# Two of the four chunks of the modulation product weighed on VectorE and turned by transposes, instead of a product on TensorE

**Profile.** One profiled execution on the slowest core, in us unless ns is written; L12 is line 12 of the kernel. 1 busy time (PEld: TensorE's weight loads), 2 busy tenths in 40 slices (PEclk: granted clock), 3 DMA queues, 4 the chain that ended last, 5 costly groups with the idle time before them and its releaser, 6 DMA issues.

```text
span 951.3 us, 16326 instructions
## 1 busy us (share of the span) xinstructions
PE 927.2 (97%) x5828; PEld 798.7 (84%) x5828; DVE 577.5 (61%) x1269; ACT 446.5 (47%) x804; POOL 51.2 (5%) x75
## 2 busy tenths in 40 slices
PE   7999999999999999999999899999999999999996
PEld 6688888888888888888888689889999999888884
DVE  3445655636736557357374757788888888733325
ACT  7244534435444445363443454655665665523222
POOL 2000000000000000000000001411211111000000
PEclk9999999999999999999999999999999999999998
DMA  9866341443324324334143112367877886432302
GB/s 305 252 184 170 111 133 47 131 133 110 122 76 132 110 69 128 112 110 154 45 133 96 38 53 81 104 155 176 185 184 180 178 196 146 156 110 89 110 1 89
DMA packets 166516, 121.19 MB, mean 127 GB/s; under 512 B 4662, under 2 KB 149198, under 8 KB 166478
## 3 DMA queue, kind: packets, MB, share of 16 engines
q1 hardware_dynamic: 161088, 111.17, 38.9%
q0 software_dynamic: 5184, 9.44, 6.6%
q10 hardware_dynamic: 206, 0.08, 0.0%
HBM read 109.13 MB, written 2.10 MB: 117 GB/s over the span
## 4 chain that ended last, share of the span: by engine, by line
PE 89%; DVE 5%; ACT 2%; POOL 1%; DMA 1%; issue 1%; SPq 1%; DVEq 0%; ACTq 0%
PE bank L778 14%; PE bank L780 13%; PE bank L779 13%; PE bank L983 7%; PE bank L986 7%; PE bank L985 7%; PE bank L1032 4%; PE bank L1033 4%; PE bank L1034 4%; PE bank L860 3%; PE bank L836 3%; PE bank L803 1%; PE bank L796 1%; PE bank L818 1%; PE bank L869 1%; PE bank L871 1%
## 5 line engine op out<-in xcount | busy, mean ns | idle before, releaser
L1379 DVE TENSOR_TENSOR wl<-raw,wh 128x1024 fp32r<-128x1024 f32 (+1 forms) x127 | 150.2, 1183 | 166.2 <-ACT wh L1090 165.6
L778 PE MATMUL bank<-hh,wl 128*128 128x512 f32 x544 | 218.1, 401 | 0.0
L780 PE MATMUL bank<-hl,wh 128*128 128x512 f32 x544 | 212.4, 390 | 0.0
L779 PE MATMUL bank<-hh,wh 128*128 128x512 f32 x544 | 212.0, 390 | 0.0
L1090 ACT ACTIVATE wh<-raw 128x1024 fp32r<-128x1024 f32 (+1 forms) x127 | 130.4, 1028 | 61.4 <-PE bank L1034 50.2
L778 PEld LDWEIGHTS bank<-hh,wl 128*128 128x128 f32 x544 | 102.3, 188 | 23.9 <-issue 3.5
L780 PEld LDWEIGHTS bank<-hl,wh 128*128 128x128 f32 x544 | 102.1, 188 | 22.2
L779 PEld LDWEIGHTS bank<-hh,wh 128*128 128x128 f32 x544 | 102.3, 188 | 19.5
L1161 ACT ACTIVATE probs<-probs,nmax 128x256 f32<-128x256 f32 (+1 forms) x128 | 61.8, 484 | 67.5 <-DVE nmax L1455 67.5
L983 PE MATMUL bank<-th,wl 128*128 128x256 f32 x304 | 86.2, 284 | 1.6 <-ACT p_copy L1247 0.9
L986 PE MATMUL bank<-tl,wh 128*128 128x256 f32 x304 | 86.0, 283 | 0.0
(11 more groups left out here) (220 smaller groups left out, 1609.2 us busy)
## 6 DMA issues: line engine op xcount, KB each, us to landing
raw<-in_attn_w_in SPq DMA_DIRECT2D x72, 512.0 KB, 3.8
ada_raw<-in_w_ada SPq DMA_DIRECT2D x16, 1024.0 KB, 6.1
raw<-in_ffn_w_up SPq DMA_DIRECT2D x25, 512.0 KB, 4.2
sums<-in_ffn_w_up SPq DMA_DIRECT2D x36, 256.0 KB, 3.4
raw<-in_ffn_w_down SPq DMA_DIRECT2D x17, 512.0 KB, 3.3
sums<-raw POOLq DMA_DIRECT2D x27, 256.0 KB, 4.8
ada<-in_w_ada SPq DMA_DIRECT2D x16, 256.0 KB, 6.6
raw<-in_attn_w_out SPq DMA_DIRECT2D x8, 512.0 KB, 3.6
```

Source lines behind the costliest of these rows:

```text
L778: nc.tensor.matmul(bank[:], wl[:, slot, t], xh[:, t], start=(t == 0), stop=False)
L779: nc.tensor.matmul(bank[:], wh[:, slot, t], xh[:, t], start=False, stop=False)
L780: last = nc.tensor.matmul(bank[:], wh[:, slot, t], xl[:, t], start=False, stop=(t == KT - 1))
L1379: nc.vector.tensor_tensor(dst, src, high.bitcast(F32), ALU.subtract).then_inc(done, 1)
```

**Old kernel.**

| what | before |
|---|---|
| median of three runs | 953.76 us |
| the profiled execution: its time, its span | 953.11 us, 951.3 us |
| TensorE (PE) busy over the span | 927.2 us, 97% |
| VectorE (DVE) busy over the span | 577.5 us, 61% |
| ScalarE (ACT) busy over the span | 446.5 us, 47% |
| 35 to 40 us: PE, DVE, ACT busy; granted clock | 5.00, 0.20, 0.60 us; 1.00 |
| 45 to 50 us: PE, DVE, ACT busy; granted clock | 5.00, 1.04, 1.32 us; 1.00 |

**Task.**

```python
cond = jax.nn.silu(c)                                  # 1024
mod = cond @ w_ada[i] + b_ada[i]                       # (1024) @ (1024 x 6144)
sh1, sc1, g1, sh2, sc2, g2 = jnp.split(mod, 6, axis=-1)
h = rms_norm(x, norm_mix[i]) * (1 + sc1) + sh1         # 512 x 1024
y = dilated_mixture_attention(h, attn_w_in[j], attn_w_out[j])   # begins with h @ w_in
x = x + g1 * y
h = rms_norm(x, norm_ffn[i]) * (1 + sc2) + sh2
x = x + g2 * conv_ffn(h, ...)
```

**Modification.** For chunks 2 and 3 the eight products on TensorE, the copy on ScalarE and the four column products are gone. VectorE weighs the eight tiles of `w_ada` by the conditioning, one after the other, and adds them up in `mod_rows`; TensorE turns the sum by four transposes of 128 x 128; VectorE adds up along the free axis what the transposes left in the bank, and goes on as before. The eight steps of chunk 2 follow the low forms of chunk 1; those of chunk 3 stand in two halves around the low forms of chunk 2. On TensorE `turn_chunk` stands where the product of chunk 2 was, and behind the high products of tiles 4 and 5 for chunk 3; a `hold` of 10 becomes one of 8.

```diff
@@ TensorE @@
+            def turn_chunk(c):
+                pe.wait_ge(chunk_step, KT * (c - 1))
+                pe.wait_ge(rows_copied, 2)
+                if c == 3:
+                    pe.wait_ge(chunk_summed, 1)
+                for i in range(NT):
+                    last = nc.tensor.transpose(rows_bank[:, P * i:P * (i + 1)], mod_rows[:, c % 2, P * i:P * (i + 1)], ident[:])
+                last.then_inc(chunk_turned, 1)
...
             start_lows((0, 1), (RING,))
-            start_modulation(2)
+            turn_chunk(2)
             start_highs((2, 3), (RING,))
-            start_lows((2, 3), range(2))
-            start_columns(2)
-            start_lows((2, 3), (2, 3))
-            hold(10)
-            start_modulation(3)
-            start_highs((4, 5), range(2))
-            start_columns(3)
-            start_highs((4, 5), (2, 3))
+            start_lows((2, 3), range(FIRST))
+            hold(8)
+            start_highs((4, 5), range(FIRST))
+            turn_chunk(3)
             start_lows((4, 5), range(FIRST))
             for s in range(FIRST):
                 start_highs((6, 7), (s,))
@@ ScalarE @@
-            copy_rows(2)
             start_high(2)
-            copy_rows(3)
             start_high(3)
@@ VectorE, start_gains(c) for c >= 2 @@
+                    dve.wait_ge(chunk_turned, c - 1)
+                    nc.vector.tensor_reduce(chunk_cols[:, c - 2], rows_bank[:].rearrange("p (t n) -> p t n", n=P), AX.X,
+                                            ALU.add).then_inc(chunk_summed, 1)
@@ VectorE @@
+            def weigh_chunk(c, tiles):
+                for t in tiles:
...
+                    if t == 0:
+                        ins = nc.vector.tensor_scalar(to, ada1_slice(c, t), cond[:, 4, 0:1], None, ALU.mult)
+                    else:
+                        dve.wait_ge(chunk_step, KT * (c - 2) + t)
+                        ins = nc.vector.scalar_tensor_tensor(to, ada1_slice(c, t), cond[:, 4, t:t + 1], to, ALU.mult, ALU.add)
+                    ins.then_inc(chunk_step, 1)
...
             start_gains(1)
             split_qkv(0, 3)
+            start_wide(1)
             start_low(1)
-            for c in (2, 3):
-                start_gains(c)
-                start_low(c)
+            weigh_chunk(2, range(KT))
+            start_gains(2)
+            start_wide(2)
+            weigh_chunk(3, range(4))
+            start_low(2)
+            weigh_chunk(3, range(4, KT))
+            start_gains(3)
+            start_wide(3)
+            start_low(3)
```

More of the change, by code:

```diff
@@ L150, in decoder_layer @@
         mod_rows = tensor(scope_s, "mod_rows", [P, 2, T])
+        chunk_cols = tensor(scope_s, "chunk_cols", [P, 2, NT])
         diag1 = tensor(scope_s, "diag1", [P, T])
@@ L218, in decoder_layer @@
         same_done = sem("same_done")
+        chunk_step, chunk_turned, chunk_summed = sem("chunk_step"), sem("chunk_turned"), sem("chunk_summed")
         h_ready, l_ready = sem("h_ready"), sem("l_ready")
@@ L719, in start_columns @@
                 if c:
-                    pe.wait_ge(mod_step, 2 * c - 1)
+                    pe.wait_ge(mod_step, 1)
                 for i in range(4):
@@ L1101, in copy_rows @@
                 act.wait_ge(rows_done, c + 1)
-                if c >= 2:
-                    act.wait_ge(mod1_done, c - 1)
                 nc.scalar.activation(mod_rows[:, c % 2], rows_bank[:], ACT.Copy).then_inc(rows_copied, 1)
@@ L1389, in start_gains @@
                 lo, hi = ADA1[c]
-                dve.wait_ge(mod1_done, c + 1)
-                dve.wait_ge(start_taken, KT + 2)
-                nc.vector.tensor_tensor(of_tiles(mod, lo, hi), cols_bank[:, 4 * c:4 * (c + 1)].rearrange("p (g t) -> p g t", g=2),
+                if c < 2:
+                    dve.wait_ge(mod1_done, c + 1)
+                    dve.wait_ge(start_taken, KT + 2)
+                    of_chunk = cols_bank[:, 4 * c:4 * (c + 1)]
+                else:
+                    dve.wait_ge(chunk_turned, c - 1)
+                    nc.vector.tensor_reduce(chunk_cols[:, c - 2], rows_bank[:].rearrange("p (t n) -> p t n", n=P), AX.X,
+                                            ALU.add).then_inc(chunk_summed, 1)
+                    dve.wait_ge(chunk_summed, c - 1)
+                    of_chunk = chunk_cols[:, c - 2]
+                nc.vector.tensor_tensor(of_tiles(mod, lo, hi), of_chunk.rearrange("p (g t) -> p g t", g=2),
                                         of_tiles(cols_a, lo, hi), ALU.add).then_inc(mod_step, 1)
@@ L1404, in start_norm, with start_wide @@
                     nc.vector.tensor_tensor(xs[:, t], xT[:, t], spread1[:], ALU.mult).then_inc(xs_done, 1)
-            def start_low(c):
+            def weigh_chunk(c, tiles):
+                for t in tiles:
+                    if t == 0:
+                        dve.wait_ge(mod1_done, c - 1)
+                    if t % 2 == 0:
+                        dve.wait_ge(ada1_in[4 * c + t // 2], 32)
+                    to = mod_rows[:, c % 2]
+                    if t == 0:
+                        ins = nc.vector.tensor_scalar(to, ada1_slice(c, t), cond[:, 4, 0:1], None, ALU.mult)
+                    else:
+                        dve.wait_ge(chunk_step, KT * (c - 2) + t)
+                        ins = nc.vector.scalar_tensor_tensor(to, ada1_slice(c, t), cond[:, 4, t:t + 1], to, ALU.mult, ALU.add)
+                    ins.then_inc(chunk_step, 1)
+            def start_wide(c):
                 for t in range(*ADA1[c]):
@@ L1412, in start_low @@
                                             ).then_inc(xn_done, 1)
+            def start_low(c):
                 for t in range(*ADA1[c]):
@@ L1422, in _ @@
             split_qkv(0, 2)
+            start_wide(0)
             start_low(0)
```

**Forecast.** TensorE, busy without a gap from 25 us on, would wait for VectorE's chained steps: tile 6 1.2 us late, about 0.8 for another stall, plus small crossings, 2.3 us in all. Forecast 956.2 us, range 954.7 to 959.5.

**Effect.** New time over old: 1.0032, so close to no change.

The changed kernel took 957.11 us (median of 11 runs, 955.51 to 958.48), the kernel before 954.22 us beside it (11 runs, 951.63 to 954.69): a ratio of 1.0032, with a 95% interval of 1.0024 to 1.0039. It is slower by 2.9 us.

The account below looks back on a forecast made before the run.

Parts of the forecast that it names:

- slower for this reason: Prologue: VectorE gets sixteen steps that follow one another, and TensorE's in-order transposes wait for them; chance of slower 0.70.
- VectorE's price: Accumulating steps on VectorE: 0.75 us each, as the same operation on the same shape takes elsewhere in the prologue.
- The chain of chunk 2: Eight steps on VectorE, from 35.20 us, after the second pair of low forms, to about 41.2 us.
- The first stand: TensorE ahead of the first transposes: through with earlier work at 37.2 us, it stands for about 4 us.
- The second stand: TensorE, there at about 49 us, stands again for 2 us until VectorE's last four steps end at 51.2.
- a fall of the granted clock: Upward risk: a 4 us stand might lower TensorE's clock; a few microseconds at the lower level cost about 2 more.
- The sum in the prologue: Delay from late forms, a further stall and small crossings between engines: 2.3 us expected.
- The first product on tile 6: Follows tile 6's first high form, forecast at 53.7 us against 52.48 before: 1.2 us late.
- a second stall: First strip, behind tile 6's first product: second high form and low forms, 0.8 to 1.5 us behind, cost about 0.8.
- The late loads: Loads that wait for the last low forms come some 4 us later, leaving them little slack.
- nothing later gives anything back: After the prologue: none of the expected 2.3 us is regained, since TensorE is then busy throughout.

**Why the prediction was right, and where it was off.**

**The main cause: two chains of eight steps on VectorE.** The change took a product of 1.92 us per chunk off TensorE and gave VectorE eight steps that each wait for the one before: 0.48 and 7 x 0.75 us with their crossings, some 6.2 us per chunk. The high and low forms of the next tiles, for which TensorE has to wait, come behind the chain of each chunk. The prediction said slower for this reason, and the runs bear it out: with half of the steps left out (four tiles of `w_ada` in place of eight, in both chunks) the kernel took 951.27 us instead of 957.11, and the prologue, from the first high product of chunk 1 to the first product of strip 4, was 6.04 us shorter, for eight steps worth some 6.5. Keeping TensorE busy in its stand, or drawing due products ahead, gave back half a microsecond of the prologue at most while both chains were there.

**VectorE's price.** It was taken from the same operation elsewhere (0.75 us), and the steps measured 751 ns. The chain of chunk 2 was put at 35.2 to 41.2 us, eight times 0.75 with no crossings, and ran from 35.29 to 41.50: two small errors nearly cancel, since the first step is shorter (0.48 us) and the others start 0.81 us apart. The Trainium skill, in "VectorE: DVE Perf Modes", "The perf-mode tier table (the rule you actually need)", gives fp32 `tensor_scalar` the doubled rate and fp32 `tensor_tensor` the plain one. The trace agrees in the direction, with a factor of 1.6 rather than 2: the first step, with a tile and a scalar, takes 0.48 us, and the seven that also read the sum take 0.75; the accumulating form itself is not in that table.

**Why a product on TensorE was cheap.** Before, the eight products of a chunk were recorded as 16 of some 0.6 us in 32 columns each, 9.6 us in all, which took 1.92 us from the first start to the last end: they start in groups of four within 20 ns, and the groups some 0.43 us apart. The Trainium skill, "TensorE: Matmul & The Clock Gate", "Part 3: Packing small matmuls — row/col tiling", says that narrow products in different strips of the array run side by side; the trace agrees.

**The first stand, predicted at 4 us.** It measured 4.03 us. That by itself was not the loss. With 32 idle transposes in it the kernel took 957.33 us, and with twelve due products drawn ahead of the transposes 956.84 us. TensorE's order decides only where it waits: fill the stand ahead of chunk 2, and another of 2 to 3.4 us opens ahead of chunk 3.

**The second stand, predicted at 2 us, did not take place, and the step that failed is the clock.** The prediction kept a fall of the granted clock out of its sum, as a possibility that would cost some 2 us more. The clock did fall, to 0.50 by the end of the stand of 4 us, and TensorE's eight low products took 3.56 us in place of 2.0. But it cost about 0.5 us and not 2: the slower TensorE reached the transposes of chunk 3 at 52.1 us, when their sum (51.95) was just there, so that the fall used up the slack that the prediction had booked as a second stand. What it did cost is that the four transposes of chunk 2, which are in the chain, took 1.11 us at the lower clock and 0.66 at the full one. With the clock kept up by idle transposes, the prologue was 0.48 us shorter and the second stand was there, 2.08 us. A fall is this cheap only where such slack follows: with the transposes of chunk 2 drawn behind due products the clock fell behind the stand ahead of chunk 3 instead, where no slack is left, and the prologue took 27.78 us, though the last high forms came 0.5 us earlier than in the changed kernel. The Trainium skill, "TensorE: Matmul & The Clock Gate", "What's actually happening", gives the array two levels, 1.2 and 2.4 GHz; the stretches here show both, 0.50 and 1.00.

**The sum in the prologue.** The prediction had 2.3 us, and the prologue measured 2.57 more than before (27.51 and 24.94), but the terms are off in opposite ways. The first product on tile 6 was put 1.2 us late and came 2.07 late, counted from the first high product of chunk 1. In absolute times it came at 54.74 us where 53.7 had been worked out: some 0.3 from the end of the chain, 0.5 from the transposes at the lower clock (1.11 us where 0.60 was put), and the rest small crossings. Behind it 0.8 for a second stall and 0.3 for crossings were added, and 0.50 was measured.

**The late loads, named as a small risk, were a term of their own.** The load of strip 5 stands behind a load that waits for the last low form. ScalarE could start on the strip 4.3 us later, TensorE was only 2.8 us later, and VectorE, with the steps on the next piece of `w_ada` behind it, kept TensorE waiting for the values, 0.86 us in one place. From the first product of strip 4 to the first transposes of the accumulated `w_ada` it took 29.87 us in place of 28.77: 1.10 us more, which the prediction left out of its sum ("little slack"). With strip 5's load drawn ahead, this stretch was back at 28.7 us, and the time was 954.82 us.

**The total is near in part by luck.** It was forecast 2.4 us above the 953.76 known then (956.2), and came out 2.9 above the kernel before that ran beside it. In the profiles 1.1 us was missed at the late loads, 0.3 in the prologue and 0.2 ahead of it, and 0.9 came back around 655 us, where the kernel before waited and the changed one did not, although the prediction said that nothing later gives anything back. Why it came back was not pursued; in all six profiles of changed kernels that stretch is 0.5 to 0.9 us shorter than in the one profile of the kernel before.

**Half of the change is not at fault.** With chunk 2 back on TensorE and only chunk 3 on VectorE the time was 953.24 us, 3.9 us less than with both, and not clearly different from the kernel before (ratio 0.9984 to 1.0002).

**What to carry to other kernels.**

An engine that is idle for 70% of a stretch (VectorE in the kernel before, 35 to 53 us) is not free for a chain: what counts is how long the dependent steps take from the first input to the last result (here 6.2 us on VectorE against 1.92 on TensorE, both without what brings the sum into columns), and what waits behind that result. When a stand appears on the bounding engine, ask what released it before filling it: filled with idle work, or with work drawn ahead, it opened again at the next result of the same chain. And follow what a late result gates, loads above all: a transfer that waits for the last low form turned into a second loss 15 us later.

**What the hardware showed that was not expected.**

A stand of the same length lowers the clock in one execution and not in another. Some 550 us into every one of these kernels TensorE stands for 2.6 us. In the kernel before, the transposes behind it and the stretch of 548 to 551 us read:

```profile
547.31 1.06 PE L836 MATMUL bank<-ident,probs 128*128 128x128 f32 x8 [2.59 <-DVE p_t L1439]
```

```profile
548.00:551.00 3.00, 3.00 (x38) 2.42 (x37) 0.66 (x1) 0.60 (x1) 0.00 (x0) 1.00 0.02 5
```

In the kernel with only chunk 3 on VectorE, the same place:

```profile
547.27 1.94 PE L844 MATMUL bank<-ident,probs 128*128 128x128 f32 x8 [2.60 <-DVE p_t L1478]
```

```profile
548.00:551.00 3.00, 3.00 (x19) 2.25 (x19) 0.69 (x1) 0.60 (x1) 0.00 (x0) 0.57 0.02 5
```

The wait is 2.59 us in the one and 2.60 in the other; the clock is 1.00 behind the first and 0.57 behind the second, and from these transposes to the first product that waits for a weight of the output projection it takes 14.86 us and 16.39. Of the seven traces, four show the longer stretch and three the shorter. None of the edits touches that part of the program, but it is 1.5 us, half of what was to be measured here: single executions of such a kernel can't be compared at that size, while the time between two instructions on either side of the change can.

The medians hold a share of it too. With only chunk 3 on VectorE, the five executions with a mean granted clock of 0.997 took 951.89 to 952.84 us and the six at 0.995 and 0.996 took 953.24 to 954.54; of the 24 beside them of the kernel before, the ten at 0.997 have a median of 952.98 us and the others, at 0.993 to 0.996, one of 954.58. Like with like, chunk 3 alone is 0.4 to 0.5 us faster than the kernel before, half of the 0.9 that the medians of all show.
